# The next stage's first output tile multiplied inside the stage that makes its input

## The diff under test

At seven borders TensorE multiplies the first output tile of the next stage at the end of the block before, waiting for each k tile's split by itself; the next block then skips that tile. The borders are: short convolution to `merge`, `merge` to the residual product (twice), the residual products to the queries and to the MLP, attention to `xo`, the MLP to the second projections. The sum of squares and the root move into the earlier block where a norm stands between (not at the second projections, where the sums move from the first tile's k = 3 to the second tile's k = 0). Wherever a block splits the next stage's weights ahead, it now splits two tiles: one before in the `add_product`, `merge` and MLP blocks, three before in the block ahead of `rwkv_features`.

```diff
+    def split_some(self, pool, n):
         self.begin()
-        self.ahead = 1
-        self.split_tile(pool, 0, 0)
+        self.ahead = n
+        for u in range(n):
+            self.split_tile(pool, 0, u)
+
+    def multiply_early(self, pe, parts, hi, lo, before):
+        self.begin()
+        self.early = True
+        self.ready(pe, 0, 0)
+        for out, kts in parts:
+            last = self.multiply(pe, 0, out, hi, lo, kts=kts, before=before)
+        last.then_inc(self.core.tile_done, 1)
...
 # LateNorm
+    def dve_total(self, dve):
+        dve.wait_ge(self.squared, KT)
+        dve.wait_ge(self.added, KT - 2)
+        dve.tensor_tensor(self.acc[0], self.acc[0], self.sq[0], ALU.add).then_inc(self.totalled, 1)
+
     def dve_factor(self, dve):
-        dve.tensor_tensor(self.acc[0], self.acc[0], self.sq[0], ALU.add).then_inc(self.totalled, 1)
-        dve.wait_ge(self.made, 1)
         dve.reciprocal(self.factor[:], self.factor[:]).then_inc(self.made, 1)
...
 # add_product
             weights.split(pool)
             if late:
-                late.weights.split_one(pool)
+                late.weights.split_some(pool, 2)
...
             rolled(pe, weights.turns, turn)
+            if late:
+                def before(k):
+                    pe.wait_ge(late.split, k + 1)
+                    if k == KT - 3:
+                        late.pe_sums(pe)
+
+                pe.wait_ge(free[0], KT // 2)
+                late.weights.multiply_early(pe, [([c.ps[:, 0], c.ps[:, 1]], range(KT))], *late.dst, before)
...
+            if late:
+                late.act_root(act)
...
+                late.dve_total(dve)
...
 # mlp, the end of its last group
+                pe.wait_ge(taken, groups * pairs * 4)
+                late.weights.multiply_early(pe, [([c.ps[:, 0], c.ps[:, 1]], range(KT))], *late.dst,
+                                            lambda k: pe.wait_ge(late.split, k + 1))
...
 # rwkv_lora_inputs
-                following.split_first(pool)
+                following.split_some(pool, 2)
...
 # ShortConv.pe
+        pe.wait_ge(self.copied, 2 * CT)
+        pe.wait_ge(self.product, 2 * CT)
+        def before(k):
+            if k >= CT:
+                pe.wait_ge(self.split, 2 * (k - CT) + 2)
+        self.following.multiply_early(pe, [([c.ps[:, 0], c.ps[:, 1]], range(CT)), ([c.ps[:, 2], c.ps[:, 3]], range(CT, KT))],
+                                      c.br_hi, c.br_lo, before)
...
 # merge
+                def before(k):
+                    for h in range(2):
+                        pe.wait_ge(split[h], k + 1)
+                for h in range(2):
+                    pe.wait_ge(scaled[h], 2 * KT - 2)
+                following.multiply_early(pe, [([c.ps[:, 0], c.ps[:, 1]], range(KT))], c.h_hi, c.h_lo, before)
...
 # attention
-            sum_values(quads - 1)
+            def before(k):
+                if k == KT - 2:
+                    sum_values(quads - 1)
+                pe.wait_ge(split, 4 * (k // 2) + (2 if k % 2 else 1))
+                pe.wait_ge(split, 4 * (k // 2) + (4 if k % 2 else 3))
+            pe.wait_ge(exps, n_steps)
+            following.multiply_early(pe, [([ps[:, 0], ps[:, 1]], range(KT))], c.br_hi, c.br_lo, before)
...
 # second_projections
-            weights.split_tile(pool, 0, 1)
...
-                        if first(i) and u == 0 and k == 3:
+                        if first(i) and u == 1 and k == 0:
                             norm_sums()
```

More of the change, by code:

```diff
@@ L97, in __init__ @@
         self.per = len(sources)
-        self.begun, self.ahead = False, 0
+        self.begun, self.ahead, self.early = False, 0, False
         self.slots = 3 if self.per % 3 == 0 else 2
@@ L183, in split_first, with skip @@
             self.split_tile(pool, 0, u)
-    def split_one(self, pool):
+    def split_some(self, pool, n):
         self.begin()
-        self.ahead = 1
-        self.split_tile(pool, 0, 0)
+        self.ahead = n
[8 more added lines that the diff above has]
+        last.then_inc(self.core.tile_done, 1)
+    def skip(self, i, u):
+        return self.early and first(i) and u == 0
     def share_first(self):
@@ L384, in begin @@
                                                               for n in ("rounded", "split", "squared", "added"))
-    def begin_factor(self):
         self.totalled, self.summed, self.made = (self.c.sem(f"{self.name}_{n}") for n in ("totalled", "summed", "made"))
@@ L735, in turn @@
                     wait(pe, free[u], i)
-                    weights.multiply(pe, u, [c.ps[:, 2 * u], c.ps[:, 2 * u + 1]], *src).then_inc(c.tile_done, 1)
+                    if not weights.skip(i, u):
+                        weights.multiply(pe, u, [c.ps[:, 2 * u], c.ps[:, 2 * u + 1]], *src).then_inc(c.tile_done, 1)
             rolled(pe, weights.turns, turn)
+            if late:
[5 more added lines that the diff above has]
+                late.weights.multiply_early(pe, [([c.ps[:, 0], c.ps[:, 1]], range(KT))], *late.dst, before)
         @block.scalar
@@ L817, in build @@
     def build(norm, late):
-        norm.begin_factor()
         late.begin()
@@ L838, in _ @@
                     w.split(pool)
-                late.weights.split_tile(pool, 0, 0)
+                late.weights.split_some(pool, 2)
             @block.tensor
@@ L848, in up_turn @@
                             wait(pe, taken, (g * pairs + i) * 4 + (2 * u - 2))
[L849 to L852, removed]
+                            if not w_up.skip(i, u):
+                                w_up.multiply(pe, u, [c.ps[:, 2 * u], c.ps[:, 2 * u + 1]], c.h_hi, c.h_lo).then_inc(c.tile_done, 1)
                     def down_turn(i):
@@ L865, in _ @@
                     rolled(pe, pairs, down_turn)
+                pe.wait_ge(taken, groups * pairs * 4)
+                late.weights.multiply_early(pe, [([c.ps[:, 0], c.ps[:, 1]], range(KT))], *late.dst,
+                                            lambda k: pe.wait_ge(late.split, k + 1))
             @block.scalar
             def _(act):
-                norm.act_root(act)
                 for g, (w_up, w_down) in enumerate(streams):
@@ L2396, in _ @@
                 weights.split(pool)
-                following.split_one(pool)
+                following.split_some(pool, 2)
             @block.tensor
@@ L2402, in turn @@
                     for u in range(2):
+                        if weights.skip(i, u):
+                            continue
                         weights.ready(pe, i, u)
@@ L2585, in turn @@
                         wait(pe, copied[u], i)
[L2586 to L2589, removed]
+                        if not weights.skip(i, u):
+                            weights.multiply(pe, u, [c.ps[:, 2 * u], c.ps[:, 2 * u + 1]], c.br_hi, c.br_lo).then_inc(c.tile_done, 1)
                 rolled(pe, KT // 2, turn)
-            @block.scalar
-            def _(act):
-                norm.act_root(act)
             @block.vector
@@ L3025, in _ @@
                 for u, n in enumerate(kinds):
-                    weights.ready(pe, i, u)
-                    wait(pe, copied, i * len(kinds) + (u - 1))
+                    if not weights.skip(i, u):
+                        weights.ready(pe, i, u)
+                        wait(pe, copied, i * len(kinds) + (u - 1))
                     m, at_k = amid.get(u, (None, None))
@@ L3032, in between @@
                             sums(m, i)
-                        if first(i) and u == 0 and k == 3:
+                        if first(i) and u == 1 and k == 0:
                             norm_sums()
-                    weights.multiply(pe, u, [c.ps[:, 2 * (u % 2)], c.ps[:, 2 * (u % 2) + 1]], c.h_hi, c.h_lo,
-                                     before=between).then_inc(c.tile_done, 1)
+                    if not weights.skip(i, u):
+                        weights.multiply(pe, u, [c.ps[:, 2 * (u % 2)], c.ps[:, 2 * (u % 2) + 1]], c.h_hi, c.h_lo,
+                                         before=between).then_inc(c.tile_done, 1)
                     if first(i) and u == 2:
```

## What the kernel has to compute

```python
merged = sigmoid(ga + bg_a) * (out_a @ w_proj_a) + sigmoid(gb + bg_b) * (out_b @ w_proj_b)
x = x + merged @ w_out_mix
x = x + memory_cross_attention(rms_norm(x, norm_xattn), mem_n, w_q, w_kv, w_xo)
hm = rms_norm(x, norm_mlp)
x = x + jnp.square(jax.nn.relu(hm @ w_up)) @ w_down
# second layer: rms_norm, proj = xn @ w_in_2, two branches, merged as above, x + merged @ w_out_2
```

## Where the time went without the edit

| what | value |
|---|---|
| time, median of 3 (lowest, highest) | 3248.59 us (3248.03, 3255.66) |
| profiled execution: own time, span | 3255.73 us, 3254.0 us |
| PE busy | 2993.8 us, 92% of the span |
| DVE, ACT, POOL busy | 1551.8, 764.8, 1085.8 us |
| one `L265` matmul of 128x512, median | 389 to 396 ns, pipelined |
| last product of `xo`/`out_mix` style block: DVE `L750`, `L407`, `L416`, alone | 1.22, 1.28, 1.22 us |
| the same `L407`, `L416` where POOL splits weights at the same time | 2.47, 3.42 us |
| POOL `L160` + `L163`, the split of one weight tile | 2.42 + 3.26 us |
| DVE `L432`, reciprocal of the norm's factor | 6.55 us |
| PE wait at the start of the `xo` block (after attention) | 2.3 us |
| PE wait for the last quad of attention before its last value product (`L2662`) | 2.1 us |
| PE wait at the start of the last block (`L779`), which needs the last `L750` of 1.22 us | 1.6 us |
| second projections: block's first rows at 2089.43 us, its total of squares (`L3163`) ends at | 2098.74 us |

### Its profile

The page is one execution under the profiler, slowest core; times in us unless marked ns, Lnnn a source line. Parts: engine busy times, 40 slices in busy tenths (PEclk is TensorE's granted clock), DMA queues, the critical chain, the costliest instruction groups (busy, mean ns, idle before and its releaser), DMA issues. The chain is left out here.

```text
span 3254.0 us, 49590 instructions
## 1 busy us (share of the span) xinstructions
PE 2993.8 (92%) x20734; PEld 2378.4 (73%) x20734; DVE 1551.8 (48%) x1578; ACT 764.8 (24%) x1093; POOL 1085.8 (33%) x546
## 2 busy tenths in 40 slices
PE   6799788999999998999999999999997889978898
PEld 5567677778877765788888888777886778745677
DVE  4745443323454433561524335677677433368640
ACT  3233222221001113210000001333322322356200
POOL 6333111335334420444444444311122434300242
PEclk8899899999999999999999999999998899989999
DMA  4322432343142111111111111122333423220231
GB/s 147 98 91 107 116 92 64 114 126 94 32 130 65 39 39 33 45 46 45 52 45 46 52 46 46 38 71 66 91 105 111 107 86 123 90 94 30 81 94 71
DMA packets 340581, 249.63 MB, mean 77 GB/s; under 512 B 46034, under 2 KB 309385, under 8 KB 340410
## 3 DMA queue, kind: packets, MB, share of 16 engines
q1 hardware_dynamic: 340410, 247.15, 25.7%
HBM read 187.99 MB, written 59.12 MB: 76 GB/s over the span
## 5 line engine op out<-in xcount | busy, mean ns | idle before, releaser
L160 POOL TENSOR_TENSOR w_hi<-w_raw,ones 128x1024 fp32r<-128x1024 f32 x170 | 414.5, 2438 | 1390.6 <-PE ps L265 1035.2
L265 PE MATMUL ps<-h_hi,w_hi 128*128 128x512 f32 x2224 | 721.6, 405 | 54.0 <-DVE h_lo L338 14.3
L265 PE MATMUL ps<-h_lo,w_hi 128*128 128x512 f32 x2224 | 695.7, 393 | 0.0
L265 PE MATMUL ps<-h_hi,w_lo 128*128 128x512 f32 x2224 | 694.8, 393 | 0.0
L265 PEld LDWEIGHTS ps<-h_hi,w_hi 128*128 128x128 f32 x2224 | 421.5, 191 | 178.9 <-issue 69.5
L265 PEld LDWEIGHTS ps<-h_lo,w_hi 128*128 128x128 f32 x2224 | 422.9, 190 | 89.5
L265 PEld LDWEIGHTS ps<-h_hi,w_lo 128*128 128x128 f32 x2224 | 422.2, 190 | 89.6
L163 POOL TENSOR_TENSOR w_lo<-w_raw,w_hi 128x1024 fp32r<-128x1024 f32 x170 | 443.9, 2611 | 13.3
L265 PE MATMUL ps<-branch_hi,w_hi 128*128 128x512 f32 x512 | 164.8, 403 | 18.6 <-PEq L2217 6.1
L176 POOL TENSOR_TENSOR w_lo<-w_raw,w_hi 128x1024 fp32r<-128x1024 f32 x30 | 74.2, 2474 | 313.4 <-ACT w_hi L171 313.4
L877 ACT CAST hid_hi<-w_raw 128x512 f32 (+1 forms) x64 | 39.8, 622 | 578.8 <-DVE w_raw L905 578.8
(11 more groups left out here) (454 smaller groups left out, 4128.8 us busy)
## 6 DMA issues: line engine op xcount, KB each, us to landing
w_raw<-in_w_in_dram SPq DMA_DIRECT2D x91, 512.0 KB, 4.8
w_raw<-in_w_up_dram SPq DMA_DIRECT2D x32, 512.0 KB, 4.0
w_raw<-in_w_down_dram SPq DMA_DIRECT2D x32, 512.0 KB, 4.1
w_raw<-in_w_kv_dram SPq DMA_DIRECT2D x16, 512.0 KB, 4.0
mix_gates<-mix_sig SPq DMA_DIRECT2D x16, 512.0 KB, 3.0
mix_gate_b<-mix_gates SPq DMA_DIRECT2D x32, 256.0 KB, 4.1
mix_gates<-w_raw SPq DMA_DIRECT2D x16, 512.0 KB, 2.6
x_in<-in_x_dram SPq DMA_DIRECT2D x8, 512.0 KB, 7.2
```

Source lines behind the costliest of these rows:

```text
L160: pool.tensor_tensor(c.w_hi[:, s], c.w_raw[:, s], c.ones[:].unsqueeze(1).broadcast_to([P, KT, P]), ALU.mult).then_inc(c.w_rounded, 1)
L265: last = pe.matmul(o, w[:, s, k], a[:, k - offset, (half + h) * width:(half + h + 1) * width], start=(k == kts[0] and w is c.w_hi and a is ...
```

## Forecast, written ahead of the run

TensorE was taken as the limit, losing idle time and clock at the borders. Merges 16.5, residual products 12, convolution 8.4, features 5, attention 2 and second projections 2 made 46 us: 3203 us, between 3190 and 3222.

## Measured

The edit saved 1.1% of the run time.

The changed kernel takes 3213.51 us (3212.17 to 3216.12, 4 runs) against 3249.49 us (4 runs) of the kernel before: ratio 0.9887, 95% interval 0.987 to 0.9904, thus 36 us or 1.1% less. Timed a second time beside other kernels it was 3217.66 against 3249.86 us, 0.9903 (0.9886 to 0.9919).

A forecast was written before the change was run, and what follows sets the result against it.

The forecast's parts named there:

- The 46 us that were forecast: Total gain over all borders: merges 16.5, residual products 12, convolution 8.4, features 5, attention 2, second projections 2.
- TensorE is the limit at the borders: Next to a border TensorE is busy 10.96 of 11.00 us; what it loses are the borders' idle times.
- the 8.25 counted each: At the two borders after merge, idle time and clock together were to give 16.5 us (11.9 + 2 x 2.7 - 0.8).
- The restart at the lower clock: Behind a border 19 matmuls took 6.93 us at a granted 0.50 to 0.60, thus 2.7 us more than at 1.00.
- The convolution's border gives 8.4 us: Short convolution to first merge: 6.1 us idle plus 2.7 of clock, less 0.4 that stay, gives 8.4 us.
- The residual products' borders give 12 us: Two residual products with a norm: 10.2 + 5.4 - 0.8 = 14.8 us, less 3, gives 12.
- the stretched chain: POOL's second split (5.7 us) stretches DVE's last steps, so totals wanted at k = 5 come late: 3 us lost.
- The second projections give 2 of 7.4 us: Sums at the block's first product wait for totals; most of the 7.4 us comes back as wait, 2 are left.
- Features 5: Border into the features, where the third weight split held the block open: 5 us gained.
- attention 2: Border after attention: 2 us gained, because the last value product's chain still ends it.
- Slower, if the new waits were to stop TensorE in each early tile: Wait and low clock paid in early tiles and again at seven borders, 2.7 us or so each: 3267 us; slower 0.02.

## Afterwards

### Why the prediction was right in direction and range, and a quarter too large

**What happened.** The change took 36 us of 3249.5 (ratio 0.9887, 0.987 to 0.9904). The main cause: TensorE, busy 92% of the time, stood idle at the stage borders while the last feature tile was taken out, rounded and split, and a first output tile of the next stage, 10.8 us of work, now fills that time. With the idle time goes the lower clock behind it. In the two traces the idle time put down to block ends fell from 43.2 us, at the seven borders and the one into the features, to 2.9 us, while new waits elsewhere brought 17.6 us back and an old one of 2.1 us went; TensorE's busy time for the same matmuls fell by 19.0 us. The splits of weights alone, with no early tile, took 3254.8 us against 3251.6: no gain. The 46 us that were forecast were missed mainly at the convolution's border and the two residual products', 14 us together in the traces; the features and attention gave 3.6 us more than counted, which hid part of it.

**TensorE is the limit at the borders, and the idle time is what can be won.** Right. At the merges' ends the waits of 11.9 us became 0.9, and the borders gave 7.7 and 8.0 us, idle time and clock together, for the 8.25 counted each.

**The restart at the lower clock costs 2.7 us a border, and comes back.** Right, and nearly in size. The forecast took it from 19 matmuls that needed 6.93 us at 0.50 to 0.60. With the idle time of five borders of the kernel before filled with matmuls that nobody reads, the kernel fell from 3251.6 to 3236.65 us, and 4 us behind the border held 15 matmuls at a granted 1.00 instead of 10 at 0.50. That is 14 us by the ratio of the times and 11.4 by the traces, for 13.5 expected. The Trainium skill, "TensorE: Matmul & The Clock Gate", Part 1: The HAM clock gate, says that "the default state is throttled, and activity releases the throttle"; these traces agree, since the same matmuls in a new block ran at 0.50 behind 5.1 us of idle time and at 1.00 where matmuls filled it.

**The convolution's border gives 8.4 us.** This step failed; the border gave nothing (+0.2 us in one trace of the changed kernel, +1.3 in another). The forecast summed the idle time ahead of the first tile and did not follow what the stage needs next. With the first tile done, the merge's block has one tile of 10.8 us left before the third tile's weights are due; their load stands behind 2 MB of gates in the queue and is issued 3.8 us after the block opens, the split ends 16.5 us after it, and TensorE waits 5.3 us and restarts at 0.50. Before, with two tiles to multiply at the start, the same load, issued 4.8 us after the block opened, was in time: the third tile was wanted only 24.5 us after it. With the early tile taken back at this border alone the kernel took 3213.16 us, the changed one on the same chip 3217.66, with overlapping intervals of the ratios. With the weights' load put ahead of the gates' the 5.3 us went, but a wait of 2.9 us for the fourth tile's weights came, and the trace gave 3.1 of the 8.4 us.

**The residual products' borders give 12 us after 3 us are lost to the stretched chain.** The mechanism was right, its price was mis-sized: they gave 6.6 us (4.7 and 1.9) in one trace and 8.0 (4.7 and 3.3) in a second, so 7 to 8 of the 14.8 us were lost, not 3. POOL's split of the second weight tile runs beside DVE's last steps, two of which took 2.47 and 3.42 us instead of 1.28 and 1.22. The total, wanted at k = 5, came late: waits of 2.5 and 2.6 us. Behind the second one the four matmuls of sums took 3.36 us instead of 1.95, at the lower clock; in the second trace of the same kernel they took 1.96 behind the same wait. The forecast counted about 1.5 us of wait a border and no clock for it; that the clock held behind three of these four waits is luck, not something that the forecast had worked out. The waits make 5.1 us of the loss. Another 1.1 us had never been there to win: at the second of the two borders (`xo` to the MLP) the restart cost 1.6 us and not 2.7, by the kernel whose idle time was filled. The rest of what the first trace lost is mostly the lower clock. With the sums moved to k = 7 both waits went and the two borders gave 7.4 and 6.1 us in the trace, 13.5 together, near the 14.8 that had been summed before the loss was taken off; the whole time, 3210.84 us, fell by no more than its intervals can tell. The Trainium skill, "GPSIMD Engine Reference", 1. Specifications, names "contention with DVE instructions in a 2-port perf mode or with two SBUF inputs". This trace agrees: the addition that takes one operand from PSUM stayed at 1.22 us beside a running split, the two with both operands in SBUF did not.

**The second projections give 2 of 7.4 us, because the sums now stand ahead of the block's first product.** Right in size, 2.3 us, and in the wait; the sum left out two clock terms that nearly cancel. TensorE waited 5.7 us there for the first total, and its eight matmuls of sums took 6.52 us, where the two groups of four took 1.88 and 1.98 before: 2.7 us of lower clock, which stand against the restart that went at the border itself.

**Features 5, attention 2.** They gave 6.5 and 4.1. Splitting two tiles instead of three ahead of the features took 5.0 of the 5.3 us of wait away, in the kernel with the splits alone too, and 1.6 us of lower clock with it, a term that the forecast had put at nothing. At attention the waits of 2.1 and 2.3 us became 1.5 and 0.5, 2.4 us less, near the 2 counted. The other 1.7 us or so were clock again, but not of the next stage, which had run at 1.00 before as well: the last eight value products took 5.37 us behind their wait and take 3.60 now that the early tile's matmuls stand before them.

**Slower, if the new waits were to stop TensorE in each early tile.** New waits came at five of the seven borders, 1.5 to 6.4 us over the traces, and none at the two merges'. They took back less than the border had cost at four of the five, and all of it at the convolution's.

### What to carry to other kernels

Work pulled ahead over a border is worth the idle time there and the restart at the lower clock behind it, which a filler of unread matmuls can price by itself. But the stage behind then starts one tile further on: look up when its next inputs are issued, and what stands ahead of them in the queue, before the gain is counted. A helper moved beside the last steps of a stage (here the second weight split) can stretch exactly the chain that the early work waits for, so consume that chain's end as late as the tile allows; here the trace shows that gain, and the whole time does not resolve it.

### What the runs showed of the hardware that was not expected

- An idle time of 0.3 to 0.5 us at a border left the granted clock at 1.00 (10 us behind `out_mix` in the kernel after: 42 matmuls in 10.00 us); one of 5.3 us was followed by 0.50; one of 2.9 us, in the run with the weights' load first, by 0.66 over the next 5 us.
- Idle times between these went either way, even in two executions of one kernel: behind 2.64 us the four matmuls of sums took 3.36 us in one trace of the changed kernel and 1.96 in another; behind 2.47 us they took 1.95; behind 2.15 us eight value products took 5.37 us instead of 3.60; and 2.27 us ahead of the `xo` block left the clock at 1.00.
- With gates and weights in flight together the DMA engines moved 250 to 297 GB/s at a busy share of 0.87 to 0.94, and the split of a weight tile of 512 KB, loaded in two halves, began 7.6 us after its issue, where it was 3.8 us with the same load ahead of the gates'.
- 112 added matmuls made a kernel 14 us faster.
